# Splitting the normalization behind the experts over VectorE, ScalarE and GpSimd

## The chip, the cores and the metric

The kernel runs on one core of one Trainium2 chip. The metric is the device time of one execution in microseconds. All data is float32.

## What is computed

The reference is one inference step of a decoder with two layers, for 512 prompt tokens and 8 sample tokens that share all weights. Each layer is a mixer, an output projection, a residual and layer norm, a mixture of 16 experts, and a second residual and layer norm. The change touches only that second norm:

```python
def layer_norm(x, g, b):
    mu = jnp.mean(xf, axis=-1, keepdims=True)
    var = jnp.mean(jnp.square(xf - mu), axis=-1, keepdims=True)
    return ((xf - mu) * lax.rsqrt(var + LN_EPS)).astype(x.dtype) * g + b
...
    ffn = hier_moe(x, P['w_group'][li], P['b_group'][li], ...)
    return layer_norm(ALPHA * x + ffn, P['ln_ffn_g'][li], P['ln_ffn_b'][li])
```

## The kernel before

The 520 tokens lie as five tiles of rows in X: ORDER puts the tile with the 8 sample tokens first and the four tiles of 128 prompt tokens behind it. A row has 1024 elements. The function combination(l, R) is called once for each layer and returns a list of work for each engine; the engines run these lists in the order written and wait for each other through counting semaphores.

Behind the experts of a layer, GpSimd gathers for every tile two rows of expert output per token from memory into YG (ys_in). ScalarE multiplies the first of them by its routing weight (weigh). VectorE adds both to the scaled residual, with the row sum as a by-product, and forms the negative mean (residual: lines 1715, 1716, 1718). ScalarE squares the centred row, sums it, and takes the square root (deviation: lines 1677, 1678; sd_ready). VectorE then takes the reciprocal of the deviation (line 1725), centres and multiplies by the weights g (line 1726), and multiplies by that reciprocal and adds the bias b (line 1727), which counts up xn_ready (normed). The small statistics of a row stand in LNS, which has two slots, used by tiles in turn. So residual(i) of VectorE waits until tile i - 2 has left its slot, from i = 2 on. VectorE's order is residual(0), residual(1), normed(0), residual(2), normed(1), residual(3), normed(2), residual(4), normed(3), normed(4).

In layer 0 more is interleaved. TensorE waits for xn_ready of the first tile, transposes it (line 1005), ScalarE copies the transposed tile into XT (transposed_out, line 1013), and TensorE runs the projections of the sample tokens: three units for queries and three for values (line 2262), which ScalarE empties (line 2414; behind("queries"), behind("sample values")). In the middle of these TensorE transposes the second tile. When ScalarE has emptied the last of the sample values it copies that second tile out, and TensorE begins the wide projections of the prompt (line 2265). They and all attention of layer 1 follow. SyncE's loads of cache pages (PGS, line 2061) wait for sd_ready of chosen tiles, the fourth for xn_ready of all five, because PGS lies over YG. In layer 1 nothing is interleaved: SyncE waits for xn_ready of each tile and stores it (line 184), and the kernel ends.

A dve_chain.link(...) makes VectorE wait for its own preceding instruction.

Of the kernel before, what the change touches and what calls it, by code (L numbers as in the profile page):

```python
# [17 lines left out]
ALU = mybir.AluOpType  # L18
ACT = mybir.ActivationFunctionType
# [10 lines left out]
NT = PT + 1  # L30
# [36 lines left out]
def rows(t):  # L67
    return P if t < PT else NB


ORDER = [PT] + list(range(PT))
# [60 lines left out]
def build(nc, I, O, stop=None):  # L132
    ctx = ExitStack()
    with ctx:
        def sb(name, shape, dt=F32, c=ctx):
            return c.enter_context(nc.sbuf_tensor(name, shape, dt))

        def sem(name):
            return ctx.enter_context(nc.semaphore(name))
# [8 lines left out]
        X = sb("X", [P, NT, D])  # L148
# [12 lines left out]
        def at(name, offset, shape, dt=F32):  # L161

            return nc.alloc_sbuf_tensor_at(name, shape, dt, offset=base + offset)
# [15 lines left out]
        act_chain, dve_chain, pool_chain = Chain(sem("act_step")), Chain(sem("dve_step")), Chain(sem("pool_step"))  # L179
# [579 lines left out]
        def memory_attention(l):  # L759
# [211 lines left out]
        ln_in, mm_ready, mm_used, var_ready, sd_ready, xn_ready = (  # L971
            sem(n) for n in ("ln_in", "mm_ready", "mm_used", "var_ready", "sd_ready", "xn_ready"))
# [36 lines left out]
        def transposed_out(nc, act, t, n, turns=2):  # L1009
            r = rows(t)  # L1010
            act.wait_ge(xt_ready, n + 1)
            for c in range(2):
                last = nc.scalar.activation(XT[:, 4 * c:4 * c + 4, t * P:t * P + r],  # L1013
                                            PB[4 + 2 * (n % turns) + c][:, :].rearrange("p (k n) -> p k n", k=4)[:, :, 0:r], ACT.Copy)
            last.then_inc(xt_out, 1)
# [622 lines left out]
            return dict(sp=on_sp, pe=on_pe, act=on_act, dve=on_dve)  # L1638

        ys_in = [sem(f"ys_in{t}") for t in range(NT)]  # L1640
        sum_done, y_weighed = sem("sum_done"), sem("y_weighed")

        def combination(l, R):


            YG = at(f"YG{l}", 0, [P, NT, 2, D])
            GB = at(f"GBF{l}", 40960, [P, 2, D])
            LNS = at(f"LNSF{l}", 134016, [P, 2, 20])
            n0 = norms[0]
            norms[0] += NT  # L1650
            SLU, WT2 = R["SLU"], R["WT2"]

            def on_sp(sp):
                sp.wait_ge(y_all, l + 1)
                for c, name in enumerate(("ln_ffn_g", "ln_ffn_b")):
                    sp.dma_start(GB[:, c, :], I[name][l:l + 1, :].broadcast_to([P, D])).then_inc(ln_in, 16)

            def on_pool(pool):
                pool.wait_ge(y_all, l + 1)
                for i, t in enumerate(ORDER):  # L1660
                    for q in range(2):
                        nc.gpsimd.indirect_dma_start(YG[0:rows(t), i, q, :], None, YS,  # L1662
                                                     bass.IndirectOffsetOnAxis(ap=SLU[0:rows(t), q, t:t + 1], axis=0)).then_inc(ys_in[t], 16)

            def on_act(act, behind=None):
                def weigh(i):
                    t = ORDER[i]
                    r = rows(t)
                    act.wait_ge(ys_in[t], 32 * (l + 1))
                    nc.scalar.activation(YG[0:r, i, 0, :], YG[0:r, i, 0, :], ACT.Copy, scale=WT2[0:r, 0, t:t + 1]).then_inc(y_weighed, 1)  # L1670

                def deviation(i):
                    t, n = ORDER[i], n0 + i
                    r = rows(t)
                    st = LNS[0:r, n % 2, :]
                    act.wait_ge(var_ready, n + 1)
                    act_chain.link(act, nc.scalar.activation(YG[0:r, i, 0, :], X[0:r, t, :], ACT.Square, bias=st[:, 2:3], accum_out=st[:, 3:4]))
                    nc.scalar.activation(st[:, 14:15], st[:, 3:4], ACT.Sqrt, scale=1.0 / D, bias=st[:, 16:17]).then_inc(sd_ready, 1)

                weigh(0)  # L1680
                weigh(1)
                deviation(0)
                weigh(2)
                deviation(1)
                weigh(3)
                if behind:
                    transposed_out(nc, act, ORDER[0], n0, 1)
                deviation(2)
                weigh(4)
                if behind:  # L1690
                    behind("queries")
                deviation(3)
                if behind:
                    behind("sample values")
                    transposed_out(nc, act, ORDER[1], n0 + 1, 1)
                deviation(4)
                if behind:
                    for i in range(1, NT):
                        if i > 1:
                            transposed_out(nc, act, ORDER[i], n0 + i, 1)  # L1700
                        behind(i)

            def on_dve(dve, first_tile=None):
                stt = nc.vector.scalar_tensor_tensor

                def residual(i):
                    t, n = ORDER[i], n0 + i
                    r = rows(t)
                    st = LNS[0:r, n % 2, :]
                    dve.wait_ge(ys_in[t], 32 * (l + 1))  # L1710
                    dve.wait_ge(y_weighed, NT * l + i + 1)
                    if i >= 2:
                        dve.wait_ge(xn_ready, n - 1)
                    y0, y1, x = YG[0:r, i, 0, :], YG[0:r, i, 1, :], X[0:r, t, :]
                    dve_chain.link(dve, stt(x, x, ALPHA, y0, ALU.mult, ALU.add))  # L1715
                    stt(x, y1, WT2[0:r, 1, t:t + 1], x, ALU.mult, ALU.add, accum_out=st[:, 0:1]).then_inc(sum_done, 1)  # L1716
                    dve.wait_ge(sum_done, NT * l + i + 1)
                    nc.vector.tensor_scalar(st[:, 2:3], st[:, 0:1], -1.0 / D, None, ALU.mult).then_inc(var_ready, 1)  # L1718

                def normed(i):  # L1720
                    t, n = ORDER[i], n0 + i
                    r = rows(t)
                    st, x = LNS[0:r, n % 2, :], X[0:r, t, :]
                    dve.wait_ge(sd_ready, n + 1)
                    dve_chain.link(dve, nc.vector.reciprocal(st[:, 15:16], st[:, 14:15]))
                    dve_chain.link(dve, stt(x, x, st[:, 2:3], GB[0:r, 0, :], ALU.add, ALU.mult))  # L1726
                    stt(x, x, st[:, 15:16], GB[0:r, 1, :], ALU.mult, ALU.add).then_inc(xn_ready, 1)  # L1727

                dve_chain.link(dve, nc.vector.memset(LNS[:, :, 16:17], EPS))
                dve.wait_ge(ln_in, 64 * (l + 1))  # L1730
                residual(0)
                for i in range(NT):
                    if i + 1 < NT:
                        residual(i + 1)
                    normed(i)
                    if first_tile and i == 3:
                        first_tile()

            return dict(sp=on_sp, pool=on_pool, act=on_act, dve=on_dve, first=n0)

        def feed_forward(l):
# [28 lines left out]
            def on_dve(dve):  # L1770
                first["dve"](dve)
                work["dve"](dve, lambda dve: first["dve"](dve, rest=True))

            return dict(sp=on_sp, pe=on_pe, act=on_act, pool=first["pool"], dve=on_dve), extra_tiles(l, R), combination(l, R)

        def half_slab(n):
# [995 lines left out]
def prepare(nc, inputs, stop=None):  # L2772
    arrays, I, O = {}, {}, {}
    for name, a in lay_out(inputs).items():
        arrays["in_" + name] = a
        I[name] = nc.dram_tensor("in_" + name, a.shape, mybir.dt.from_np(a.dtype), kind="ExternalInput").ap()
    for name, shape in OUTS.items():
        O[name] = nc.dram_tensor("out_" + name, shape, F32, kind="ExternalOutput").ap()
    build(nc, I, O, stop)
    return arrays  # L2780
# [19 lines left out]
```

## Time and profile before

| what | us |
|---|---|
| median of three runs | 1302.02 |
| lowest and highest run | 1300.72 and 1314.39 |
| the profiled execution, its own time | 1304.94 |
| its span in the profile | 1303.1 |

The span is the time from the first to the last event of the program on the core; the time is measured around it. The rows that are read from this one execution are those of the section before the last. Times in them are microseconds from the span's start, durations follow them. PE is TensorE, DVE is VectorE, ACT is ScalarE, POOL is GpSimd and SP is SyncE.

### The profile page before, as it was taken

To read this page: it belongs to the slowest core of one execution; us is meant where nothing else is said; L and a number is where in the kernel's file an instruction comes from. 1 tells how busy PE (TensorE), PEld (TensorE's weight loads), DVE (VectorE), ACT (ScalarE), POOL (GpSimd) and SP (SyncE) were. 2 spreads that over 40 slices of the span, in tenths; PEclk is the share of its full clock that TensorE was granted. 3 is DMA by queue.
4 is the path that set the end of the run, shared out by engine and by line. 5 is a ranking of instruction groups with operands and counts; after the bars stand their busy time and mean duration, and the time that the engine had idled before them with its cause. 6 is when DMAs were issued, how large, how long until landed. Compare 5 with 4: busy or idle time off the path is not lost. (4 is left out here: it accounts for less than half of the span.)

```text
span 1303.1 us, 22267 instructions
## 1 busy us (share of the span) xinstructions
PE 1146.1 (88%) x8916; PEld 706.7 (54%) x8916; DVE 396.8 (30%) x1037; ACT 267.0 (20%) x697; POOL 80.8 (6%) x111
## 2 busy tenths in 40 slices
PE   7999999989999999828999978998976997999960
PEld 5888888854464333217887755553553444333220
DVE  2223212354433111153010132343343435111118
ACT  2222212031012111142110112322343101211014
POOL 0000000000006000030000000000000002300011
PEclk9999999979999999968999978997886998999995
DMA  8755563177436999999999927999623603899944
GB/s 260 251 175 171 196 219 82 46 290 276 177 130 244 348 421 396 323 352 310 362 359 350 352 84 271 334 331 355 228 99 130 284 7 135 312 379 372 427 165 185
DMA packets 130982, 331.86 MB, mean 255 GB/s; under 512 B 10031, under 2 KB 67552, under 8 KB 121278
## 3 DMA queue, kind: packets, MB, share of 16 engines
q1 hardware_dynamic: 115774, 275.02, 58.6%
q0 software_dynamic: 10064, 37.54, 7.5%
q10 hardware_dynamic: 5040, 17.86, 3.4%
q8 instruction: 71, 1.16, 0.3%
q14 instruction: 33, 0.27, 0.1%
HBM read 286.21 MB, written 44.19 MB: 254 GB/s over the span
## 5 line engine op out<-in xcount | busy, mean ns | idle before, releaser
L1445 PE MATMUL bank<-W,XT 128*32 128x512 f32 x1408 | 160.6, 609 | 5.3 <-DMA W<-in_w13f 2.9
L2265 PE MATMUL bank<-XT,W 128*128 128x260 f32 x448 | 120.6, 429 | 4.7 <-DVE CAT L2525 3.2
L1096 PE MATMUL bank<-WOUT,CAT 128*128 128x512 f32 x256 | 111.6, 594 | 0.0
L2265 PEld LDWEIGHTS bank<-XT,W 128*128 128x128 f32 x448 | 93.9, 215 | 29.6 <-issue 8.0
L1445 PEld LDWEIGHTS bank<-W,XT 128*32 128x32 f32 x1408 | 44.4, 112 | 105.5 <-issue 102.2
L485 PE MATMUL bank<-XT,WH 128*128 128x260 f32 x448 | 100.0, 384 | 0.0
L485 PEld LDWEIGHTS bank<-XT,WH 128*128 128x128 f32 x448 | 84.6, 190 | 13.3
L485 PE MATMUL bank<-WH,XT 128*128 128x256 f32 x384 | 84.0, 379 | 0.6 <-DMA WH<-in_w_a 0.6
L1467 PE MATMUL bank<-WD,GT 128*32 128x512 f32 x704 | 80.0, 595 | 1.6 <-DVE GT L1544 1.6
L1096 PEld LDWEIGHTS bank<-WOUT,CAT 128*128 128x128 f32 x256 | 48.0, 190 | 57.9 <-issue 57.8
L485 PEld LDWEIGHTS bank<-WH,XT 128*128 128x128 f32 x384 | 72.5, 190 | 10.6 <-DMA WH<-in_w_a 1.1
L1536 DVE TENSOR_TENSOR XT<-bank,XT 128x256 f32<-128x256 f32 x22 | 9.3, 425 | 153.3 <-ACT XT L1508 153.3
L2205 PE MATMUL bank<-PGS,CAT 128*32 128x384 f32 x512 | 50.1, 516 | 5.2 <-DMA PGS<-in_VP 5.1
L2114 PE MATMUL bank<-PGS,QD 128*32 128x128 f32 x1536 | 48.5, 278 | 2.6 <-DMA PGS<-in_KP 2.6
L2265 PE MATMUL bank<-WV,XT 128*128 128x256 f32 x192 | 46.8, 400 | 1.7 <-ACT XT L1013 1.7
L2114 PEld LDWEIGHTS bank<-PGS,QD 128*32 128x32 f32 x1536 | 41.4, 111 | 10.5 <-issue 10.1
L1467 PEld LDWEIGHTS bank<-WD,GT 128*32 128x32 f32 x704 | 20.8, 110 | 45.7 <-issue 43.7
L2265 PEld LDWEIGHTS bank<-WV,XT 128*128 128x128 f32 x192 | 37.6, 200 | 8.3 <-ACT XT L1013 1.7
L1263 POOL TENSOR_SCALAR XT<-RANK,RKS,MS 128x96 f32<-128x96 f32 (+1 forms) x30 | 19.6, 666 | 341.1 <-DVE RKS L1354 341.1
L1210 PE MATMUL bank<-X,XT 128*128 128x512 f32 (+1 forms) x80 | 38.6, 637 | 2.0 <-POOL XT L1263 2.0
L1508 ACT ACTIVATE XT<-bank 128x256 f32<-128x256 f32 x22 | 8.4, 384 | 153.2 <-PE bank L1445 153.2
L1005 PE MATMUL bank<-C,X 128*128 128x128 f32 (+1 forms) x120 | 16.0, 275 | 26.3 <-DVE X L1727 26.3
(411 smaller groups left out, 1344.5 us busy)
## 6 DMA issues: line engine op xcount, KB each, us to landing
W<-in_w13f SPq DMA_DIRECT2D x32, 2048.0 KB, 11.7
PGS<-in_KP SPq DMA_DIRECT2D x128, 384.0 KB, 5.3
PGS<-in_VP SPq DMA_DIRECT2D x128, 384.0 KB, 5.0
WD<-in_w2f SPq DMA_DIRECT2D x32, 1024.0 KB, 12.1
WH<-in_w_a SPq DMA_DIRECT2D x13, 1024.0 KB, 11.2
XS<-CAT POOLq DMA_DIRECT2D x19, 512.0 KB, 5.9
WOUT<-in_w_out SPq DMA_DIRECT2D x4, 2048.0 KB, 11.8
CAT<-XS ACTq DMA_DIRECT2D x12, 512.0 KB, 9.8
```

The lines of the kernel that those rows point to most:

```text
L485: last = nc.tensor.matmul(PB[u["bank"]][:, 0:u["w"]], u["lhsT"](w, k), u["rhs"](w, k), start=(k == 0), stop=(k == KC - 1))
L1005: last = nc.tensor.transpose(PB[4 + 2 * (n % turns) + k // 4][:, (k % 4) * P:(k % 4) * P + r], X[0:r, t, k * P:(k + 1) * P], const("ident" ...
L1096: last = nc.tensor.matmul(PB[2 * (i % 2) + c][:, :], CAT[:, k, t * P:(t + 1) * P], w_out(c)[:, k, :], start=(k == 0), stop=(k == KC - 1))
L1210: last = nc.tensor.matmul(PB[banks[c]][:, :], HOT[0:r, t, g * P:(g + 1) * P], X[0:r, t, c * 512:(c + 1) * 512], start=(t == 0), stop=(t == ...
L1263: last = nc.gpsimd.tensor_scalar(HOT[:, t, c0:c1], RANK[:, 0:c1 - c0], RKS[:, t, e:e + 1], MS[:, 2, t, e:e + 1], ALU.is_equal, ALU.mult)
L1445: last = nc.tensor.matmul(PB[2 + g % 2][32 * j:32 * j + 32, :], XGT[:, g % 2, k, 32 * j:32 * j + 32], W13[:, LANES[l][g][j] % WRING, k, :] ...
L1467: last = nc.tensor.matmul(PB[5 + c][32 * j:32 * j + 32, :], GT[:, g % 2, k, 32 * j:32 * j + 32], WD2[:, LANES[l][g][j] % WRING, k, c * 512 ...
L1508: nc.scalar.activation(SIL[:, g % 2, :], PB[2 + g % 2][:, 0:FE], ACT.Silu).then_inc(s_ready, 1)
L1536: nc.vector.tensor_tensor(GA[:, g % 2, :], PB[2 + g % 2][:, FE:2 * FE], SIL[:, g % 2, :], ALU.mult).then_inc(g_ready, 1)
L2114: last = nc.tensor.matmul(bank[32 * j:32 * j + 32, q * P:(q + 1) * P], QD[:, i, 4 * g + j, :], page[:, j, i, :], start=(i == 0), stop=(i = ...
L2205: last = nc.tensor.matmul(PB[6 + c][32 * j:32 * j + 32, 0:384], weight, v, start=(p == 0), stop=(p == PAGES))
L2265: last = nc.tensor.matmul(PB[u["bank"]][0:u["m"], 0:u["w"]], u["lhsT"](w, k), u["rhs"](w, k), start=(k == 0), stop=(k == KC - 1))
```

## The change

VectorE no longer does line 1727, and no longer waits for its own reciprocal before line 1726, which now counts up a new semaphore gain_done. ScalarE gets a new step, scaled(i): it waits for gain_done and multiplies the tile in place by the reciprocal of the deviation, counting up std_done. GpSimd gets five additions of the bias behind its gathers, each of which waits for std_done and counts up xn_ready. As ScalarE now reads the reciprocal from the slot in LNS, residual(i) on VectorE waits for std_done of tile i - 2 in place of xn_ready.

```diff
@@ on_pool
+                for i, t in enumerate(ORDER):
+                    r = rows(t)
+                    pool.wait_ge(std_done, NT * l + i + 1)
+                    nc.gpsimd.tensor_tensor(X[0:r, t, :], X[0:r, t, :], GB[0:r, 1, :], ALU.add).then_inc(xn_ready, 1)
@@ on_act
+                def scaled(i):
+                    t, n = ORDER[i], n0 + i
+                    r = rows(t)
+                    act.wait_ge(gain_done, NT * l + i + 1)
+                    nc.scalar.activation(X[0:r, t, :], X[0:r, t, :], ACT.Copy, scale=LNS[0:r, n % 2, 15:16]).then_inc(std_done, 1)
+
                 weigh(0)
                 weigh(1)
                 deviation(0)
                 weigh(2)
+                scaled(0)
                 deviation(1)
                 weigh(3)
                 if behind:
                     transposed_out(nc, act, ORDER[0], n0, 1)
+                scaled(1)
                 deviation(2)
                 weigh(4)
                 if behind:
                     behind("queries")
+                scaled(2)
                 deviation(3)
                 if behind:
                     behind("sample values")
+                scaled(3)
+                if behind:
                     transposed_out(nc, act, ORDER[1], n0 + 1, 1)
                 deviation(4)
+                scaled(4)
@@ on_dve, residual(i)
                     if i >= 2:
-                        dve.wait_ge(xn_ready, n - 1)
+                        dve.wait_ge(std_done, NT * l + i - 1)
@@ on_dve, normed(i)
                     dve.wait_ge(sd_ready, n + 1)
-                    dve_chain.link(dve, nc.vector.reciprocal(st[:, 15:16], st[:, 14:15]))
-                    dve_chain.link(dve, stt(x, x, st[:, 2:3], GB[0:r, 0, :], ALU.add, ALU.mult))
-                    stt(x, x, st[:, 15:16], GB[0:r, 1, :], ALU.mult, ALU.add).then_inc(xn_ready, 1)
+                    nc.vector.reciprocal(st[:, 15:16], st[:, 14:15])
+                    stt(x, x, st[:, 2:3], GB[0:r, 0, :], ALU.add, ALU.mult).then_inc(gain_done, 1)
```

## Rows read from the trace of the kernel before

**Rows 1.** The page: span and busy time (share of the span, instructions).

```profile
span 1303.1 us, 22267 instructions
PE 1146.1 (88%) x8916; PEld 706.7 (54%) x8916; DVE 396.8 (30%) x1037; ACT 267.0 (20%) x697; POOL 80.8 (6%) x111
```

**Rows 2.** Busy time by stretch: PE, PEld, DVE, ACT, POOL; clock, DMA share, GB/s.

```profile
619.00:700.00 81.00, 81.00 (x1144) 67.87 (x1134) 4.97 (x11) 10.03 (x21) 0.00 (x0) 1.00 0.99 359
...
1100.00:1264.00 164.00, 155.80 (x1206) 52.64 (x1206) 31.12 (x79) 22.35 (x41) 19.58 (x27) 0.96 0.82 321
```

**Rows 3.** The chain that ended last, layer 1: start, length, what.

```profile
1290.51 1.30 DVE X L1727
...
1298.82 1.28 DVE X L1727
```

**Rows 4.** VectorE in order of time, layer 1: start, length, line, tiles, form.

```profile
1289.19 1.28 DVE L1726 SCALAR_TENSOR_TENSOR X<-X,LNSF,GBF 128x1024 f32<-128x1024 f32 x1
...
1291.93 1.23 DVE L1715 SCALAR_TENSOR_TENSOR X<-X,YG 128x1024 f32<-128x1024 f32 x1
...
1294.78 1.28 DVE L1726 SCALAR_TENSOR_TENSOR X<-X,LNSF,GBF 128x1024 f32<-128x1024 f32 x1
...
1298.82 1.28 DVE L1727 SCALAR_TENSOR_TENSOR X<-X,LNSF,GBF 128x1024 f32<-128x1024 f32 x1
```

**Rows 5.** ScalarE in order of time, layer 1.

```profile
1277.71 1.13 ACT L1670 ACTIVATE YG<-YG,WT 128x1024 f32<-128x1024 f32 x1
1278.75 1.13 ACT L1677 ACTIVATE YG<-X,LNSF 128x1024 f32<-128x1024 f32 x1
...
1294.71 1.15 ACT L1677 ACTIVATE YG<-X,LNSF 128x1024 f32<-128x1024 f32 x1 [4.03 <-DVE LNSF L1718]
...
1295.99 0.29 ACT L1678 ACTIVATE LNSF<-LNSF 128x1 f32<-128x1 f32 x1
```

**Rows 6.** VectorE in order of time, layer 0, the first tile and tile 4's residual.

```profile
573.09 1.27 DVE L1726 SCALAR_TENSOR_TENSOR X<-X,LNSF,GBF 8x1024 f32<-8x1024 f32 x1
574.40 1.27 DVE L1727 SCALAR_TENSOR_TENSOR X<-X,LNSF,GBF 8x1024 f32<-8x1024 f32 x1
...
587.00 1.23 DVE L1715 SCALAR_TENSOR_TENSOR X<-X,YG 128x1024 f32<-128x1024 f32 x1
```

**Rows 7.** TensorE in order of time, layer 0; brackets: idle before, and its releaser.

```profile
575.73 1.02 PE L1005 MATMUL bank<-C,X 8*128 8x8 f32 x8 [26.35 <-DVE X L1727]
...
585.66 1.40 PE L2262 MATMUL bank<-WV,XT 128*8 128x64 f32 x78 [3.59 <-issue]
...
592.21 0.52 PE L2262 MATMUL bank<-WV,XT 128*8 128x64 f32 x23 [1.97 <-issue]
...
594.84 9.88 PE L2265 MATMUL bank<-WV,XT 128*128 128x256 f32 x32 [1.65 <-ACT XT L1013]
...
618.30 1.52 PE L2114 MATMUL bank<-PGS,QD 128*32 128x128 f32 x48
```

**Rows 8.** ScalarE in order of time, layer 0.

```profile
592.78 0.90 ACT L2414 ACTIVATE VN<-bank 8x64 f32<-8x64 f32 x4 [4.79 <-PE bank L2262]
593.70 1.08 ACT L1013 ACTIVATE XT<-bank 128x512 f32<-128x512 f32 x2
```

**Rows 9.** GpSimd's groups by shape: count, busy us, mean ns, idle before.

```profile
L1263 POOL TENSOR_SCALAR XT<-RANK,RKS,MS 128x64 f32<-128x64 f32 x10 | 5.6, 571 | 0.0
...
L743 POOL MEMSET CAT<- 128x1024 f32 x1 | 1.0, 951 | 0.3 <-POOLq L2787 0.3
```

**Rows 10.** GpSimd's line 1263 alone: shortest, median and longest, both shapes.

```profile
L1263 POOL TENSOR_SCALAR XT<-RANK,RKS,MS x30: 570/678/855, 391.3 to 1107.8; 128x96 f32<-128x96 f32 x20, 128x64 f32<-128x64 f32 x10
```

**Rows 11.** VectorE while GpSimd runs line 1263: two operations of one shape.

```profile
394.96 0.42 DVE L1375 TENSOR_TENSOR RK<-RK,OV 128x80 f32<-128x80 f32 x1
...
395.69 0.24 DVE L1377 TENSOR_TENSOR RK<-RK,BC 128x80 f32<-128x80 f32 x1
```

**Rows 12.** GpSimd's gathers in order of time, layer 0, two in a row.

```profile
565.29 0.94 POOL L1662 DMA_INDIRECT YG<-YS,SLU  x1 [0.30 <-issue]
566.54 1.76 POOL L1662 DMA_INDIRECT YG<-YS,SLU  x1 [0.31 <-issue]
```

More of the change, by code:

```diff
@@ L1640, in build @@
         ys_in = [sem(f"ys_in{t}") for t in range(NT)]
-        sum_done, y_weighed = sem("sum_done"), sem("y_weighed")
+        sum_done, y_weighed, gain_done, std_done = sem("sum_done"), sem("y_weighed"), sem("gain_done"), sem("std_done")
         def combination(l, R):
```

## The prediction

> **What bounds the kernel now.** I read the page first, then the stretches, then the chain of waits, then the two combinations engine by engine. TensorE is busy for 88% of the span and VectorE for 30% [rows 1], so an instruction taken off VectorE is worth nothing by itself: it counts only where TensorE or the end of the program waits for it. In the stretches between the two combinations TensorE is nearly always busy, 81.00 of 81 us in one and 155.80 of 164 in another [rows 2]. A delay at the start of layer 1 is therefore not made up later, and I carry it to the end in full. The norm lies open in two places. In layer 1 it ends the program: the chain there runs through VectorE's lines, line 1727 of the last tile being its last instruction [rows 3]. In layer 0 TensorE stands idle for 26.35 us until line 1727 of the first tile, and later it waits for ScalarE's copy of the second transposed tile before the wide projections begin at 594.84 [rows 7]. These two places are all that the change can move.
>
> **VectorE's period: the removed instruction and the wait that takes its place.** Before, line 1726 of tile 2 starts at 1289.19 and the next residual at 1291.93, 2.74 us for lines 1726 and 1727 and the hand-over [rows 4]. After, VectorE finishes line 1726 (1.28) and then must wait for std_done of that very tile, because residual(i + 2) follows normed(i) directly in its order and needs the slot. A hand-over costs about 0.05 to 0.1 us: line 1727 of the first tile ends at 575.67 and TensorE starts at 575.73 [rows 6, 7]. The scale on ScalarE is the same operation as weigh, on the same shape: 1.13 us [rows 5]. So the period's part becomes 1.28 + 0.05 + 1.13 + 0.1 = 2.56. The saving is 0.18 us a tile, not 1.3; for residuals 2, 3 and 4 it is 0.54 in all. ScalarE is free when the scale comes, as its work between two scales is one deviation and one weigh, 1.57 + 1.04 us, beside 2.6 us of residual. The removed link behind the reciprocal is some hundredths and I leave it at nothing.
>
> **The length of GpSimd's addition.** The trace has no such instruction. From below, a memset of 128x1024 takes 0.95 us, and it reads nothing [rows 9]. From above, tensor_scalar, which reads one stream and does two operations on each element, takes 571 ns for 64 columns [rows 9] and 678 for 96 (the median of 30, 20 of which have 96) [rows 10]: 3.3 ns a column, hence 0.57 + 960 x 0.0033 = 3.8 for 1024 as an estimate. An addition has one operation a column but two streams; I take the middle, 2.4, and keep 0.95 and 3.8. For the tile of 8 rows I take the same, since VectorE's line 1726 takes 1.27 for 8 rows and 1.28 for 128 [rows 4, 6]. The Trainium skill (GPSIMD Engine Reference, Elementwise — side-by-side cycle accounting) gives 4.5 us for an addition of 2048 float32 columns; half of it, as an estimate, is 2.2, and the sum below would be 0.4 lower by it.
>
> **The tail of layer 1.** Before, from line 1726 of tile 3 (1294.78) to the end of line 1727 of tile 4 (1298.82 + 1.28) it is 5.32 us [rows 4]. After, deviation(4) stands behind scaled(3) on ScalarE, although its input is ready before line 1726 starts. The way is line 1726 1.28, hand-over 0.05, scaled(3) until the next activation may start 1.04 (starts at 1277.71 and 1278.75), deviation(4) 1.57 (from 1294.71 to 1295.99 + 0.29) [rows 5], hand-over and reciprocal 0.25, line 1726 1.28, hand-over 0.05, scaled(4) 1.13, hand-over 0.1, addition 2.4: together 9.15. That is 3.83 more, less the 0.54 of above: **+3.3**. The store behind it is unchanged.
>
> **The start of layer 1.** xn_ready of the first tile came at 574.40 + 1.27 = 575.67 [rows 6]. Now it comes at 574.36 + 0.05 + 1.13 + 0.1 + 2.4 = 578.04, 2.4 later, and TensorE's transposes and sample projections move by that. ScalarE emptied the last sample values until 592.78 + 0.90 [rows 8], which becomes 596.05. Behind it now stands scaled(3), 1.04, ahead of the copy that releases the wide projections: +3.4 with no other cost. gain_done of tile 3 is there by then: residual 4, 0.4 later than its 587.00 [rows 6] because scaled(2) stands behind the emptied queries, plus about 4.1 of residual and line 1726 is 591.5, a margin of 4.5 to 596.05. ScalarE also holds scaled(1) behind the first tile's copy, which needs the addition; that copy is done near 579.5 and gain_done of tile 1 comes at 579.8, so it hides unless the addition exceeds 2.7. The page loads that wait for sd_ready or for the last addition start some 3 to 6 us later; TensorE reads the third load only about 618.30 [rows 7], over 10 us after, so I cost them at nothing.
>
> **Two engines at one port.** std_done releases VectorE's residual and GpSimd's addition in the same moment, and all of VectorE's long operations here have two tensors in SBUF. The trace shows that the two engines disturb each other: while GpSimd runs line 1263, an operation of 128x80 with two SBUF tensors takes 0.42 us in one place and 0.24 in another [rows 11], and a gather issued while VectorE runs a residual takes 1.76 instead of 0.94 [rows 12]. An extra of 0.18 against 96 columns is 1.9 us against 1024, as an estimate. In each period VectorE idles about 1.25 us for the scale, and an addition that is pushed there blocks only the rest, 2.4 - 1.25 = 1.15. The ends are thus 0 (no effect on VectorE), 1.15, 1.9 and the whole 2.4. I take 1.5, nearer to 1.15, because in the rows GpSimd pays as well. Three additions of each layer stand against residuals (those of tiles 0 to 2). In layer 1 that is 3 x 1.5 = **+4.5**. In layer 0 the same 4.5 uses up the margin of 4.5 before scaled(3) and is hidden; but the first addition may have to wait for one VectorE operation of 1.23 first, half of which I add to the 3.4: **+4.0**.
>
> **Sum.** 3.3 + 4.5 + 4.0 = 11.8 us. On the profiled execution's own 1304.94 this is 1316.7; that execution is 2.9 above the median of the runs, on which it gives 1313.8: **1314**.
>
> **The rivals.**
> - *The port is locked for whole instructions, first come first served.* VectorE's first residual operation wins, the addition comes next, and the second operation waits for all of it. Each of the three costs 2.4, the fourth addition delays the last line 1726 by some 0.6: layer 1 is 3.3 + 7.2 + 0.6 = 11.1. In layer 0 the three exceed the margin, less what ScalarE's own queue hides: I take 5.3. Together 16.4, hence 1318.4, slower by more than 1%. It decides from a hold of about 1.9 a time on. For it: 0.42 against 0.24 [rows 11]. Against it: 0.24 for the next operation of that kind, with GpSimd still at work. The Trainium skill (SBUF — State Buffer, Who interferes with whom) states just this: a VectorE instruction with two SBUF inputs and a GpSimd instruction that reads SBUF exclude each other, and the later one is blocked entirely. By that rule this rival is the forecast; the trace agrees that there is a price and leaves its size open.
> - *The engines hardly meet.* Then only the longer way counts: 3.3 + 3.4 = 6.7, hence 1308.7. For it: the operations of rows 11 that show no extra.
> - *The start of layer 1 is swallowed and the addition is short.* TensorE loses 3.59 and 1.97 us among the sample projections to "issue", which no semaphore explains [rows 7]. If that time passes while TensorE waits for the first tile, the 2.4 vanish and only scaled(3)'s 1.04 is left; with an addition of 0.95 and no port cost layer 1 has 3.3 - 1.45 = 1.85: +2.9, hence 1305, no slower than one can tell. Against it: TensorE had already waited 26 us before it lost that time.
> - *Faster.* That needs VectorE's period to become shorter by the 1.3 us of line 1727. The wait for std_done forbids it, so I see no way to more than 1%.
>
> **How the numbers follow.** A measurement of this kernel can tell about 1%, 13 us, from no change. The forecast's own case has 0.40 and reaches, with holds between 1.15 and 1.9, from 1312 to 1316; I count 0.25 of it within 1% (to 1315) and 0.15 beyond. The full lock has 0.22, all beyond, up to 1329 if the addition takes 3.8. The engines that hardly meet have 0.27, the swallowed start 0.09, both within; 0.02 is left for faster. So faster 0.02, within 1% 0.61, slower 0.37. The range from 1306 to 1320 leaves out the swallowed start and the upper part of the lock, under 2 in 10.
>
> **What the next profile would show.** Line 1727 gone from VectorE, and in its place an idle time of about 1.2 us before line 1715, released by ScalarE's scale; its period in layer 1 no shorter than before. Additions of 2.4 us. Lines 1715, 1716 and 1726 longer than 1.3 while an addition runs, if the port is contended; at 1.2 to 1.3 if not. About 3 us between deviation(4) becoming ready and its start in layer 1. The wide projections beginning near 599 in place of 594.84. The prediction would be wrong if the additions take under 1.5 or over 3, if the residuals are stretched by none or by all of an addition, or if the delay at the start of layer 1 doesn't reach the end.

## The result and the profile after

The changed kernel takes 1312.65 us in the median of 8 runs (1306.93 to 1319.23), the kernel before 1301.37 in 8 (1297.55 to 1315.28): a ratio of 1.0085, 95% interval 1.0046 to 1.0123, or 11 us more with an interval of 6 to 16. The forecast was 11.8. The page of the profiled execution after, span and busy time, against [rows 1]:

```profile
span 1317.4 us, 22277 instructions
...
PE 1141.9 (87%) x8916; PEld 705.2 (54%) x8916; DVE 396.3 (30%) x1027; ACT 278.1 (21%) x707; POOL 104.6 (8%) x121
```

Two stretches hold all that the change touches, and all runs below are compared by them, because the time of one execution varies by more than the effects that are sought. The stretch of layer 0 goes from VectorE's memset of QD, which stands just before the norm, to TensorE's first wide projection (128x256). That of layer 1 goes from VectorE's memset of LNS to the end of the last operation of the norm. The two memsets in the kernel before, in VectorE's order of time:

```profile
556.69 1.34 DVE L2613 MEMSET QD<- 128x1536 f32 x1 [6.55 <-ACT SW L1620]
...
1264.55 0.06 DVE L1729 MEMSET LNSF<- 128x2 f32 x1 [3.02 <-DMA YS<-CAT]
```

With [rows 7] and [rows 4] this gives 594.84 - 556.69 = 38.15 us in layer 0 and 1300.10 - 1264.55 = 35.55 in layer 1. In the changed kernel VectorE's order of time in layer 1 is (lines 1715, 1716 and 1726 of before are 1731, 1732 and 1742 now):

```profile
1269.03 0.06 DVE L1744 MEMSET LNSF<- 128x2 f32 x1 [3.00 <-DMA YS<-CAT]
...
1285.06 3.37 DVE L1731 SCALAR_TENSOR_TENSOR X<-X,YG 128x1024 f32<-128x1024 f32 x1 [1.32 <-ACT X L1688]
1288.46 1.28 DVE L1732 SCALAR_TENSOR_TENSOR X<-YG,WT,X 128x1024 f32<-128x1024 f32 x1
...
1289.93 1.27 DVE L1742 SCALAR_TENSOR_TENSOR X<-X,LNSF,GBF 128x1024 f32<-128x1024 f32 x1
1292.52 3.37 DVE L1731 SCALAR_TENSOR_TENSOR X<-X,YG 128x1024 f32<-128x1024 f32 x1 [1.32 <-ACT X L1688]
...
1304.84 1.27 DVE L1742 SCALAR_TENSOR_TENSOR X<-X,LNSF,GBF 128x1024 f32<-128x1024 f32 x1
...
1308.86 1.93 DVE L1742 SCALAR_TENSOR_TENSOR X<-X,LNSF,GBF 128x1024 f32<-128x1024 f32 x1
```

GpSimd's additions in the same stretch:

```profile
1285.01 2.33 POOL L1667 TENSOR_TENSOR X<-X,GBF 8x1024 f32<-8x1024 f32 x1 [1.93 <-ACT X L1688]
1292.46 2.35 POOL L1667 TENSOR_TENSOR X<-X,GBF 128x1024 f32<-128x1024 f32 x1 [5.12 <-ACT X L1688]
...
1307.37 2.35 POOL L1667 TENSOR_TENSOR X<-X,GBF 128x1024 f32<-128x1024 f32 x1 [5.11 <-ACT X L1688]
1312.05 2.34 POOL L1667 TENSOR_TENSOR X<-X,GBF 128x1024 f32<-128x1024 f32 x1 [2.34 <-ACT X L1688]
```

Three things are to be seen. Line 1727 is gone, and in its place VectorE idles 1.32 us before line 1731, until ScalarE's scale. Line 1731, 1.23 us before [rows 4], takes 3.37, and it takes that only where an addition has started, 0.05 us ahead of it: the addition ends at 1285.01 + 2.33 = 1287.34, and line 1731 ends 1.09 later, about its own length. So a period is 1292.52 - 1285.06 = 7.46 us. Before it was 5.59, and no row of VectorE but line 1731 has grown, apart from the last line 1742 (1.93), which meets the addition of 1307.37. VectorE's busy time is nearly the same as before, 396.3 us against 396.8 [rows 1]: the blocked time counts as busy. The stretch of layer 1 is 1312.05 + 2.34 - 1269.03 = 45.36, 9.8 longer.

ScalarE at the end of layer 1, scaled(3), deviation(4) and scaled(4):

```profile
1306.14 1.15 ACT L1688 ACTIVATE X<-X,LNSF 128x1024 f32<-128x1024 f32 x1 [4.84 <-DVE X L1742]
1307.19 1.13 ACT L1681 ACTIVATE YG<-X,LNSF 128x1024 f32<-128x1024 f32 x1
...
1310.83 1.15 ACT L1688 ACTIVATE X<-X,LNSF 128x1024 f32<-128x1024 f32 x1 [2.08 <-DVE X L1742]
```

Layer 0: VectorE's memset of QD, and TensorE in order of time, to be held against [rows 7]:

```profile
559.11 1.34 DVE L2628 MEMSET QD<- 128x1536 f32 x1 [6.32 <-ACT SW L1620]
```

```profile
580.40 1.02 PE L1005 MATMUL bank<-C,X 8*128 8x8 f32 x8 [28.37 <-POOL X L1667]
...
601.50 9.44 PE L2280 MATMUL bank<-WV,XT 128*128 128x256 f32 x32 [3.50 <-ACT XT L1013]
```

and ScalarE ahead of it, against [rows 8]:

```profile
597.32 0.90 ACT L2429 ACTIVATE VN<-bank 8x64 f32<-8x64 f32 x4 [1.13 <-PE bank L2277]
599.19 1.15 ACT L1688 ACTIVATE X<-X,LNSF 128x1024 f32<-128x1024 f32 x1 [0.97 <-DVE X L1742]
600.36 1.08 ACT L1013 ACTIVATE XT<-bank 128x512 f32<-128x512 f32 x2
```

TensorE starts its transposes 21.29 us after the memset, 19.04 before: +2.25. The wide projections come 42.39 after it, 38.15 before: +4.24. What came last is scaled(3), which waited 0.97 us for VectorE's line 1742 of tile 3. The two stretches together are 14.05 us longer. That the spans differ by nearly as much, 14.3, is partly chance: before layer 0's memset the changed kernel lies 2.42 behind (559.11 against 556.69), and between the two stretches it gains 2.2.

### The profile page after: what moved, and what is told of

Same layout as the page of the kernel before. It is cut to its first block and busy times, and to the rows that moved or that the text cites. A ratio compares the mean times of both kernels' runs of the same rounds, so it can differ in the third digit from the quotient of the medians.

```text
span 1317.4 us, 22277 instructions
## 1 busy us (share of the span) xinstructions
PE 1141.9 (87%) x8916; PEld 705.2 (54%) x8916; DVE 396.3 (30%) x1027; ACT 278.1 (21%) x707; POOL 104.6 (8%) x121
## 5 line engine op out<-in xcount | busy, mean ns | idle before, releaser
L2280 PE MATMUL bank<-XT,W 128*128 128x260 f32 x448 | 116.1, 417 | 4.7 <-DVE CAT L2540 3.2
L2280 PEld LDWEIGHTS bank<-XT,W 128*128 128x128 f32 x448 | 90.6, 207 | 27.1 <-issue 6.8
L1662 POOL DMA_INDIRECT YG<-YS,SLU x20 | 21.3, 1066 | 269.4 <-ACT SW L1620 263.9
```

The lines of the kernel that those rows point to most:

```text
L2280: last = nc.tensor.matmul(PB[u["bank"]][0:u["m"], 0:u["w"]], u["lhsT"](w, k), u["rhs"](w, k), start=(k == 0), stop=(k == KC - 1))
```

## The experiments

The theory, formed from the trace above, was: the addition of GpSimd and an operation of VectorE with two SBUF tensors exclude each other for their whole length, and the additions start first. A run's two stretches, the middle between them (from the first wide projection to the memset of LNS), and its time, in us. The stretches are those of the one profiled execution, the time is the median of the runs. The times come from three comparisons, in which the kernel before took 1301.4 (the changed kernel), 1301.5 (down to the order on ScalarE, without the changed kernel) and 1300.1 (the rest):

| kernel | layer 0 | layer 1 | middle | time |
|---|---|---|---|---|
| before | 38.15 | 35.55 | 669.7 | 1301.4 |
| changed | 42.39 | 45.36 | 667.5 | 1312.7 |
| no bias | 40.83 | 36.16 | 696.4 | 1333.7 |
| own slots | 41.37 | 40.60 | 662.1 | 1307.4 (one run) |
| first operand in PSUM, layer 1 | 42.21 | 41.85 | 663.3 | 1308.5 (one run) |
| order on ScalarE | 40.01 | 43.60 | 663.6 | 1311.6 (one run) |
| memset in place of addition, layer 1 | 42.03 | 37.56 | 675.5 | 1318.5 (one run) |
| residual in PSUM, layer 1 | 38.20 | 30.98 | 659.6 | 1299.7 |
| the same, three tiles | 38.15 | 31.03 | 659.5 | 1292.1 (one run) |
| late first tile, layer 0 | 62.50 | 45.51 | 660.9 | 1333.7 |

**No bias.** The loop with the additions is left out in both layers, and

```diff
-  ... scale=LNS[0:r, n % 2, 15:16]).then_inc(std_done, 1)
+  ... scale=LNS[0:r, n % 2, 15:16]).then_inc(xn_ready, 1)
-                        dve.wait_ge(std_done, NT * l + i - 1)
+                        dve.wait_ge(xn_ready, n - 1)
```

> GpSimd's five additions are left out in both layers, so the output lacks the bias of this norm; ScalarE's scale counts up xn_ready itself. Theory (the addition and VectorE's operations with two SBUF tensors exclude each other, and the addition starts first): line 1731 falls from 3.37 us to 1.22 at residuals 2 to 4, VectorE's period in layer 1 from 7.46 to 5.3, the stretch of the norm in layer 1 (memset of LNS to the end of the last tile) from 45.4 to about 36, the stretch in layer 0 (memset of QD to the first wide projection) from 42.4 to about 39, and the time to about 1300. Rival (the first residual operation is long because it starts right behind ScalarE's scale, whatever GpSimd does): line 1731 stays at 3.4, and only the additions in the tail and before the first transposes are saved, 2.4 us in each layer: about 1308.

VectorE in layer 1 (line 1731 is 1727 here):

```profile
1312.16 1.22 DVE L1727 SCALAR_TENSOR_TENSOR X<-X,YG 128x1024 f32<-128x1024 f32 x1 [1.32 <-ACT X L1684]
...
1317.48 1.22 DVE L1727 SCALAR_TENSOR_TENSOR X<-X,YG 128x1024 f32<-128x1024 f32 x1 [1.32 <-ACT X L1684]
...
1329.54 1.26 DVE L1738 SCALAR_TENSOR_TENSOR X<-X,LNSF,GBF 128x1024 f32<-128x1024 f32 x1
```

The operation that took 3.37 takes 1.22, still right behind ScalarE's scale, and the last one 1.26 in place of 1.93; the period is 5.32. The rival falls. So the whole gain of the removed line is 5.59 - 5.32 = 0.27 us a tile. Layer 1 comes down as expected, by 9.2 of the 9.8. Layer 0 does not: it takes 40.83 where about 39 was expected, so that only 1.56 of its 4.24 goes with the additions, although its transposes start 2.75 earlier after the memset (18.54 against 21.29). ScalarE copies the first transposed tile only at 579.51, 1.33 after the transposes end, behind a deviation and a weigh, and scaled(3) still stands before the copy of the second. The expected time was missed (1333.7, not 1300), for a reason outside the norm: without the bias layer 1 works on other values, and TensorE has 34 instructions more (that its tokens choose other experts is the likely reason; it is not shown):

```profile
PE 1157.7 (87%) x8950; PEld 710.5 (53%) x8950; DVE 384.7 (29%) x1031; ACT 279.3 (21%) x710; POOL 79.1 (6%) x111
```

Its stretches can be compared, its time and its middle can't.

**Own slots.**

```diff
-            LNS = at(f"LNSF{l}", 134016, [P, 2, 20])
+            LNS = at(f"LNSF{l}", 134016, [P, 6, 8])
-                    st = LNS[0:r, n % 2, :]
+                    st = LNS[0:r, i, :]
-                    if i >= 2:
-                        dve.wait_ge(std_done, NT * l + i - 1)
```

> Each tile gets its own slot in LNS, so residual(i) no longer waits for std_done; everything else stays. Theory (exclusion): the 1.3 us of idle time before line 1731 go, but each addition still takes some 2.1 us out of VectorE, now at whatever operation it meets; the period in layer 1 falls from 7.46 to 6.1 to 6.3, and the stretch of the norm from 45.4 to about 42. Rival (the loss is only that the wait makes both start at the same moment): without the wait the additions slip in beside VectorE, the period falls to 4.2 and the stretch to about 36.

VectorE, and below it GpSimd, in layer 1 (line 1732 is 1730, line 1742 is 1740):

```profile
1276.90 1.21 DVE L1729 SCALAR_TENSOR_TENSOR X<-X,YG 128x1024 f32<-128x1024 f32 x1
1278.14 1.28 DVE L1730 SCALAR_TENSOR_TENSOR X<-YG,WT,X 128x1024 f32<-128x1024 f32 x1
...
1279.72 2.98 DVE L1740 SCALAR_TENSOR_TENSOR X<-X,LNSF,GBF 128x1024 f32<-128x1024 f32 x1
1282.63 1.21 DVE L1729 SCALAR_TENSOR_TENSOR X<-X,YG 128x1024 f32<-128x1024 f32 x1
```

```profile
1278.24 3.38 POOL L1667 TENSOR_TENSOR X<-X,GBF 8x1024 f32<-8x1024 f32 x1 [3.54 <-ACT X L1688]
1283.97 3.40 POOL L1667 TENSOR_TENSOR X<-X,GBF 128x1024 f32<-128x1024 f32 x1 [2.35 <-ACT X L1688]
```

The idle time is gone, and now the exclusion shows from both sides. At 1278.24 VectorE is 0.10 us into line 1730, which keeps its 1.28; the addition takes 3.38, 1.05 more than alone. It ends at 1281.62, and line 1740, begun at 1279.72, ends 1.08 after that. The rival, that without the common start both would run side by side, falls. The period is 1282.63 - 1276.90 = 5.73, less than the 6.1 to 6.3 expected, because the addition does part of its waiting behind line 1730 while VectorE works: VectorE is held 2.98 - 1.25 = 1.73 a time, not 2.15.

**First operand in PSUM, layer 1.** The eight PSUM banks become one tensor PBW with room for four tiles (weigh(4) waits for residual(0), whose room it takes), and

```diff
+            def weighed(i, r):
+                return PBW[0:r, 1024 * (i % 4):1024 * (i % 4) + 1024] if l == 1 else YG[0:r, i, 0, :]
-                    nc.scalar.activation(YG[0:r, i, 0, :], YG[0:r, i, 0, :], ACT.Copy, ...
+                    nc.scalar.activation(weighed(i, r), YG[0:r, i, 0, :], ACT.Copy, ...
-                    y0, y1, x = YG[0:r, i, 0, :], YG[0:r, i, 1, :], X[0:r, t, :]
+                    y0, y1, x = weighed(i, r), YG[0:r, i, 1, :], X[0:r, t, :]
```

> In layer 1 alone, ScalarE's weigh writes its product to PSUM instead of YG, so the first residual operation has one tensor in SBUF and one in PSUM; the second one still has two in SBUF. Theory (only operations with two SBUF tensors are shut out): in layer 1 the first operation takes 1.25 to 1.4 us beside the addition, and the second one is blocked for what is left of it, 2.2 to 2.4 in place of 1.28; the period falls from 7.46 to about 6.4 and the stretch from 45.4 to about 42. Rival (any VectorE operation is held or slowed while GpSimd adds): the first operation stays at 3.4 and the period at 7.5. Layer 0 is as in the changed kernel.

VectorE in layer 1; the addition beside it starts at 1278.13 and takes 2.34:

```profile
1278.19 1.22 DVE L1737 SCALAR_TENSOR_TENSOR X<-X,banks 128x1024 f32<-128x1024 f32 x1 [1.32 <-ACT X L1694]
1279.44 2.12 DVE L1738 SCALAR_TENSOR_TENSOR X<-YG,WT,X 128x1024 f32<-128x1024 f32 x1
...
1284.34 1.22 DVE L1737 SCALAR_TENSOR_TENSOR X<-X,banks 128x1024 f32<-128x1024 f32 x1 [1.32 <-ACT X L1694]
```

The first operation runs through beside the addition at its full speed, and the second, with two SBUF tensors, ends at 1281.56, 1.09 after the addition. The period is 1284.34 - 1278.19 = 6.15 us (about 6.4 was expected). It is the operation with its second tensor in SBUF that is shut out, not VectorE.

**Memset in place of the addition, layer 1.**

```diff
+                    if l == 1:
+                        nc.gpsimd.memset(YG[0:r, i, 1, :], 0.0).then_inc(xn_ready, 1)
```

> In layer 1 alone, GpSimd does a memset of 128x1024 over YG's used second row in place of the addition, so layer 1's norm lacks the bias. It writes SBUF and reads none. Theory (it is GpSimd's reading that shuts out a second SBUF tensor): line 1731 takes 1.22 in layer 1 beside memsets of about 1 us, the period is 5.3 and the stretch of the norm near 36. Rival (any GpSimd operation holds VectorE for its length): line 1731 takes 1.22 + 0.9.

VectorE and GpSimd in layer 1:

```profile
1298.05 1.22 DVE L1734 SCALAR_TENSOR_TENSOR X<-X,YG 128x1024 f32<-128x1024 f32 x1 [1.32 <-ACT X L1691]
```

```profile
1297.96 0.96 POOL L1668 MEMSET YG<- 128x1024 f32 x1 [4.37 <-ACT X L1691]
```

The memset lies beside the first 0.87 us of the residual operation, which keeps its 1.22. A GpSimd operation that only writes holds nothing here; that leaves the addition's reading. The stretch of 37.56 is above the 36 expected because the first residual came 0.7 us later after the memset of LNS than in the changed kernel, and because of the memset at the end.

**Order on ScalarE.**

```diff
-                scaled(3)
                 if behind:
                     transposed_out(nc, act, ORDER[1], n0 + 1, 1)
                 deviation(4)
+                scaled(3)
                 scaled(4)
```

> ScalarE does deviation(4), and in layer 0 also the copy of the second transposed tile, before scaled(3) instead of behind it. Theory (the order on ScalarE costs the tail its scale of 1.05 us and its wait for line 1742 of tile 3): the stretch of the norm in layer 1 falls by about 2 us from 45.4, the last addition then waiting for the one before it, and the stretch in layer 0 by about 2 from 42.4. Rival (ScalarE's order is covered by the additions): no change in either stretch.

Layer 1 is 1.8 shorter and layer 0 2.4. In layer 1 the last line 1742 starts 1.72 us after the one before it, in place of 4.02, and then the two additions follow each other, as the theory has it:

```profile
1299.28 1.27 DVE L1742 SCALAR_TENSOR_TENSOR X<-X,LNSF,GBF 128x1024 f32<-128x1024 f32 x1
...
1301.00 1.27 DVE L1742 SCALAR_TENSOR_TENSOR X<-X,LNSF,GBF 128x1024 f32<-128x1024 f32 x1
```

```profile
1302.01 4.76 POOL L1667 TENSOR_TENSOR X<-X,GBF 128x1024 f32<-128x1024 f32 x2 [5.32 <-ACT X L1688]
```

**Residual in PSUM, layer 1.** Layer 0 is the old code. In layer 1 each tile has its slot, ScalarE's order is the one above, the last tile stays on VectorE, and

```diff
-                    dve_chain.link(dve, stt(x, x, ALPHA, y0, ALU.mult, ALU.add))
-                    stt(x, y1, WT2[0:r, 1, t:t + 1], x, ALU.mult, ALU.add, accum_out=st[:, 0:1]).then_inc(sum_done, 1)
+                    dve_chain.link(dve, stt(y0, x, ALPHA, y0, ALU.mult, ALU.add))
+                    stt(y0, y1, WT2[0:r, 1, t:t + 1], y0, ALU.mult, ALU.add, accum_out=st[:, 0:1]).then_inc(sum_done, 1)
...
+                        stt(x, weighed(i, r), st[:, 2:3], GB[0:r, 0, :], ALU.add, ALU.mult).then_inc(gain_done, 1)
```

> A version built from the theory. Layer 0 is as in the kernel before. In layer 1 the residual lives in PSUM from weigh to line 1742's operation, so that no operation of VectorE has two SBUF tensors; each tile has its own slot in LNS; ScalarE scales and GpSimd adds the bias for the first four tiles, and VectorE does the last tile as before. Theory (only pairs of SBUF tensors are shut out): no operation is stretched, VectorE's period is 4.2 us in place of 5.6, and the norm's stretch in layer 1 takes about 31.5 us, against 35.6 in the kernel before and 45.4 in the changed one; the time about 4 us under the kernel before, at the edge of what five rounds tell. Rival (GpSimd's addition holds VectorE whatever its operands): three holds of 2.1, 37 to 38 us.

VectorE and GpSimd in layer 1:

```profile
1275.29 1.22 DVE L1819 SCALAR_TENSOR_TENSOR banks<-X,banks 128x1024 f32<-128x1024 f32 x1
1276.54 1.29 DVE L1820 SCALAR_TENSOR_TENSOR banks<-YG,WT,banks 128x1024 f32<-128x1024 f32 x1
...
1278.08 1.27 DVE L1831 SCALAR_TENSOR_TENSOR X<-banks,LNSF,GBF 128x1024 f32<-128x1024 f32 x1
1279.27 1.22 DVE L1819 SCALAR_TENSOR_TENSOR banks<-X,banks 128x1024 f32<-128x1024 f32 x1
```

```profile
1276.63 2.35 POOL L1769 TENSOR_TENSOR X<-X,GBF 128x1024 f32<-128x1024 f32 x1 [1.83 <-ACT X L1792]
...
1284.73 2.34 POOL L1769 TENSOR_TENSOR X<-X,GBF 128x1024 f32<-128x1024 f32 x1 [1.77 <-ACT X L1792]
```

The addition lies across lines 1820 and 1831, and none of the three is stretched; the period is 3.98 us. GpSimd's gathers bear it out: the gather that ran beside the first residual operation took 1.94 us in the changed kernel (from 1276.88), and here no gather takes more than 0.97. The stretch of layer 1 is 30.98, 4.6 below the kernel before; in this gain the slots, ScalarE's order and the last tile on VectorE have their part beside PSUM. Not all of it reaches the end: from the end of the norm to the end of the span (1291.4) are 4.36 us, against 3.03 before, because SyncE stores the tiles in order and the stores of the last two both come behind the fourth addition. That leaves 3.2. The time does not show a gain: ratio to the kernel before 1.0005, interval 0.997 to 1.0041, over 12 runs, which allows at most 3.9 us.

**The same, three tiles.** GpSimd adds for the first three tiles only, and VectorE does two itself.

> As the version with the residual in PSUM, but GpSimd adds the bias for the first three tiles only, and VectorE does the last two as before. Theory: the last addition no longer trails VectorE, VectorE does one operation of 1.3 more; the stretch of the norm in layer 1 is again 31 to 32 us, and VectorE ends it.

31.03 us, as expected no different; here VectorE ends it, and only 3.03 us follow to the end of the span. Its single time of 1292.05 lies within the spread of the runs of the version before it (1289.71 to 1308.89).

**Late first tile, layer 0.**

```diff
+                    if l == 0 and i == 0:
+                        for op in 4 * (ALU.add, ALU.subtract):
+                            pool_chain.link(pool, nc.gpsimd.tensor_tensor(X[0:r, t, :], X[0:r, t, :], GB[0:r, 1, :], op))
```

> In layer 0 GpSimd adds and subtracts the bias four times over on the first tile before its addition, so that xn_ready of that tile comes some 19 us later; all else is as in the changed kernel. Theory (TensorE is busy from there on, so a delay at the start of layer 1 is carried to the end): the first wide projection comes 18 to 22 us later than in the changed kernel (a stretch of 60 to 65 us from the memset of QD, against 42.4), the time between it and the memset of LNS in layer 1 stays at 662 to 670, and the execution takes about 1332. Rival (it is made up later): the middle becomes shorter by most of the delay and the time stays near 1315.

TensorE and GpSimd in layer 0; the memset of QD is at 559.98:

```profile
622.48 9.21 PE L2283 MATMUL bank<-WV,XT 128*128 128x256 f32 x32 [2.42 <-ACT XT L1013]
```

```profile
578.59 21.80 POOL L1669 TENSOR_TENSOR X<-X,GBF 8x1024 f32<-8x1024 f32 x8 [6.22 <-ACT X L1691]
```

The wide projections come 20.1 us later than in the changed kernel, and the time is 1333.7 us, 21 above the changed kernel's (1.0262 of the kernel before in its own comparison, interval 1.0215 to 1.0309, where the changed kernel has 1.0085). The rival's 1315 falls: a delay at the start of layer 1 reaches the end, as far as runs that differ by some us can tell. The middle is 660.9, a little under the 662 to 670 expected, and 6.6 shorter than in the changed kernel's profile. That is no sign of a delay made up, for it is as short where nothing is late (659.6 with the residual in PSUM). It goes in part with TensorE's granted clock (in the rows, which have the columns of [rows 2], the third number from the end, as a share of full speed), here of the kernel before and of the residual in PSUM:

```profile
594.84:1264.55 669.71, 606.18 (x4951) 351.08 (x4951) 180.75 (x512) 130.94 (x379) 22.97 (x31) 0.91 0.72 268
```

```profile
596.47:1256.10 659.63, 591.59 (x4951) 342.99 (x4951) 181.04 (x512) 131.22 (x379) 22.98 (x31) 0.94 0.73 272
```

The same 4951 matmuls take 10 us more in the first; why the clock differs is open. GpSimd's eight operations take 21.80 us together and VectorE's operations among them 3.37, 3.24 and 3.10: the two take turns.

## Why the prediction was right, and where not

- *What bounds the kernel, and that the start of layer 1 is carried.* Right within the noise: 20.1 us of delay, 21 us of time. The middle varies from 659 to 675 us among runs that do the same work there, and not in step with the delay (659.6 at 38.2, 660.9 at 62.5). Within one comparison that is more than the whole effect, so the sum can be tested by the stretches only. The page loads, put at nothing, cost TensorE a wait of 0.3 us in the changed kernel.
- *VectorE's period.* Right in kind: the wait for std_done takes the place of line 1727. It was worth 0.27 us a tile, not 0.18.
- *The addition.* Taken as 2.4, measured 2.33 to 2.38, for 8 rows as for 128. The Trainium skill's figure (GPSIMD Engine Reference, Elementwise — side-by-side cycle accounting), halved to 2.2 as an estimate, was near it too.
- *The tail of layer 1.* Worked out as 9.15, measured 9.55 (from 1304.84 to 1314.39). In it are 0.66 for the last line 1742 against the fourth addition, which the prediction gave to its rival only; without them it was 0.26 too long. That ScalarE's order costs 1.8 us here is shown by the run that changes it.
- *The start of layer 1.* +4.0 forecast, +4.24 measured. The first transposes moved by 2.25 where 2.4 was forecast. That the total is so near is in part luck: in the 4.0 are 0.6 for a first addition that waits for a VectorE operation, and none waited (it starts at 578.01, as soon as the scale is done); in the 4.24 are 0.97 that the prediction put at nothing. The holds were to just fill the margin before scaled(3), but VectorE was last by 0.97.
- *Two engines at one port* (the way into SBUF that both would share). This step failed, in mechanism and in size: 1.5 us a time in the prediction, 3.37 - 1.22 = 2.15 measured, in layer 1 three times 0.65 = 1.95 too little. The forecast's own case let GpSimd pay a part and let the addition drain into VectorE's idle time. Neither happens, because the addition starts 0.05 to 0.07 us before the residual and so goes first, every time, just when the idle time is over. By the prediction's own bound (a hold of about 1.9 a time) it is the rival that came true, whole operations, first come first served, to which it gave 0.22; and by its own sign of being wrong (a residual stretched by all of an addition) it was nearly wrong, 2.15 of 2.33. The rival in turn had the order at the start the wrong way round: the addition goes first, not the residual. And the 0.42 against 0.24 of [rows 11] did not show the port's price: these are two different operations, and line 1375 takes 0.42 in both layers, 3.61 us after GpSimd's start in both, so the trace can't tell GpSimd's part in it. The Trainium skill's rule (SBUF — State Buffer, Who interferes with whom) says just what the runs show: 3.37 us with an addition under way and 1.22 without, 1.22 with one operand in PSUM, and 1.22 beside a memset that reads nothing. It would have been the better forecast of this term (2.4).
- *The sum.* 11.8 forecast; the stretches say 4.24 + 9.8 = 14.05, and the time says 11 with an interval of 6 to 16. That the time came within 1 us of the forecast is luck: the interval holds both 11.8 and 14.05, and just leaves out the rival's 16.4. Too little by 1.95 at the port, 0.66 at the last tile and 0.24 in layer 0, less 0.26 in the tail and 3 x 0.09 in the period. The lock's rival, 16.4, was too high by as much, 2.35: its last hold was counted right, but a hold is 2.15 and not the addition's 2.4, layer 0 hides more of them than it allowed, and it shares the 0.53 too much in the tail and the period.

## What to carry to other kernels

Before an elementwise step goes to GpSimd, look at what VectorE runs beside it: in these runs an operation with two SBUF tensors waited for what was left of a GpSimd addition that reads SBUF, and the addition waited in its turn where it came second. VectorE gave up an operation of 1.28 us a tile and was held 2.15 for it. With one of VectorE's operands in PSUM the two ran side by side, and the stretch became shorter than before the split (30.98 against 35.55); that the time does too is not shown. And a result passed on to another engine pays, by what is seen here, only if the first engine has other work until it is back: a buffer of two slots made VectorE wait out what it had handed over, and a step that stood first in the other engine's order held the last tile up.

## What was not expected of the hardware

- Blocked time shows as a longer operation, not as idle time: 3.37 us for 1.22 of work, with no releaser named and the engine's busy share unchanged.
- Of two instructions released by the same semaphore GpSimd's started first in all six cases of the changed kernel, by 0.05 to 0.07 us (1285.01 against 1285.06, 1292.46 against 1292.52).
- The addition takes the same 2.33 us on 8 partitions as 2.35 on 128.
- VectorE's long operations cost the same from PSUM as from SBUF: 1.22, 1.29 and 1.27 us against 1.22, 1.28 and 1.27.
